# Two transformer blocks on one core: gate and value projections of the feed-forward networks in seven quarter products

## The chip, the cores and the metric

The kernel runs on one NeuronCore of a Trainium2 chip. The metric is the device time of one execution in microseconds (us). Lower is better.

## The reference, cut to what matters

```python
def _swiglu(x, w_gate, w_up, w_down):
    return (jax.nn.silu(x @ w_gate) * (x @ w_up)) @ w_down
```

The input has 512 tokens of 1024 features, in float32. Three such networks stand in the chain, each 1024 -> 2816 -> 1024: the first (f1) ahead of a block of token mixers, the second (f2) behind a cross attention, the third (f3) at the very end, behind a second block with self attention and a pooling mixer. Around them stand layer norms or RMS norms and linear layers. Nothing of what is computed changes; only the way in which `x @ w_gate` and `x @ w_up` are computed does.

## The kernel before

All activations lie transposed: 8 tiles of 128 features by 512 tokens (`res`, `ahi`, `alo`). Every large product is made of three products of the fp32r type: an operand is split in a part `hi` (a cast) and a rest `lo` (a subtraction), and w_hi x_hi + w_hi x_lo + w_lo x_hi is summed in one PSUM bank.

The weights come in blocks of 1024 x 128 (512 KB), one block per output tile of 128 features, numbered through the program. For each block: SyncE loads it in one of 4 slots of `wraw` (`load_block`, L361); ScalarE casts it to `whi` (`split_hi`, L369); GpSimd makes `wlo` = `wraw` - `whi` (`split_lo`, L379), or VectorE does for odd blocks of the linear layers; TensorE runs 24 matmuls of 512 columns (`multiply`: L409 and L410 in turn for the 8 slices of the inner dimension, then 8 of L413). The first two blocks of a phase run together, slice by slice, as their operand comes from the norm (`multiply_two`, L436, L437, L442). The splits run 3 blocks ahead of the product.

A network has 22 hidden tiles in parts of 8, 8 and 6. For each part the blocks alternate gate, value (44 in all), and 8 "down" blocks follow, whose results are added to `res` (`add_res`, L1196). For each hidden tile ScalarE applies silu to the gate bank (L791), VectorE multiplies with the value bank (L1185) and splits the result (cast L1188, subtraction L1190).

Each engine works through its own program in order; semaphores join them. In a network each engine's program takes block j: its own work on block j (ScalarE: silu; VectorE: the hidden tile; TensorE: the product), then its split of block j + 3 (`hi_stream`, `lo_stream`). The program of the gate and value blocks is a hardware loop over 4 blocks at a time; the rest is straight code. At the start of the token mixer ("in") SyncE waits for its first block, issues three loads of rows (L736), and then goes on with the weights from block 4. The constant masks and restart marks are loaded at the program's start (L708, L709).

Of the kernel before, what the change touches and what calls it, by code (L numbers as in the profile page):

```python
# [33 lines left out]
RAW = 4  # L56
SPLIT = 4
AHEAD = 3
MVAL = 4
# [53 lines left out]
def build(nc, A, out):  # L113
    ctx = ExitStack()
    with ctx:
# [60 lines left out]
        hhi = take("hhi", [P, max(PARTS), T], F32R)  # L176
        hlo = take("hlo", [P, max(PARTS), T], F32R)
# [3 lines left out]
        take = region(WORK + 32 * KB)  # L181
# [17 lines left out]
        sgb = take("sgb", [P, 3, T])  # L199
        vn = cum  # L200
# [46 lines left out]
        assert ARENA >= WORK + 82 * KB, ARENA  # L247
# [55 lines left out]

        lo_ready = [sem(f"lo_ready{i}") for i in range(2)]
        block_done = sem("block_done")
        bank_free = sem("bank_free")
# [33 lines left out]
        def slot_of(ph, jj, n):  # L340
            return (ph.base + jj) % n

        def each_block(eng, ph, step):


            loops = (ph.n - 4) // 4
            done = 0
            if loops >= 2:
                with eng.Fori(0, loops) as i:
                    for jj in range(4):  # L350
                        step(i, jj)
                done = 4 * loops
            for j in range(done, ph.n):
                step(0, j)

        def load_block(eng, ph, i, jj):
            eng.wait_ge(lo_ready[slot_of(ph, jj, 2)], (ph.base + jj) // 2 + 1 + 2 * i)
            src = ph.src(2 * i + jj // 2, jj % 2) if ph.kind == "up" else ph.src(jj)
            slot = slot_of(ph, jj, RAW)
            dst = wraw[:, slot, 0:ph.K * P].rearrange("p (k f) -> p k f", f=P)  # L360
            eng.dma_start(dst, src).then_inc(raw_ready[slot], 16)  # L361

        def split_hi(eng, ph, i, jj):
            b = ph.base + jj + 4 * i
            n = ph.K * P
            slot, raw = slot_of(ph, jj, SPLIT), slot_of(ph, jj, RAW)
            eng.wait_ge(raw_ready[raw], 16 * ((ph.base + jj) // RAW + 1) + 16 * i)
            eng.wait_ge(block_done, b + 1)
            eng.copy(whi[:, slot, 0:n], wraw[:, raw, 0:n]).then_inc(hi_ready, 1)  # L369

        def split_lo(eng, ph, i, jj):
            b = ph.base + jj + 4 * i
            n = ph.K * P
            slot, raw = slot_of(ph, jj, SPLIT), slot_of(ph, jj, RAW)
            even_odd = lo_ready[slot_of(ph, jj, 2)]
            if isinstance(i, int) and b >= 2 and lo_owner(b) != lo_owner(b - 2):
                eng.wait_ge(even_odd, RAW // 2 + b // 2)
            eng.wait_ge(hi_ready, b + 1)
            eng.tensor_tensor(wlo[:, slot, 0:n], wraw[:, raw, 0:n], whi[:, slot, 0:n],  # L379
                              ALU.subtract).then_inc(even_odd, 1)  # L380

        def wait_lo(eng, ph, i, jj):
            eng.wait_ge(lo_ready[slot_of(ph, jj, 2)], RAW // 2 + (ph.base + jj) // 2 + 1 + 2 * i)

        def lo_owner(b):

            return DVE if b == 1 or (b % 2 and blocks[b][0].name in DVE_SPLITS) else POOL

        def ahead(split, eng, ph, i, jj, owner=None):

            if isinstance(i, int):
                b = ph.base + jj + AHEAD
                if b < len(blocks) and (owner is None or lo_owner(b) == owner):
                    split(eng, blocks[b][0], 0, blocks[b][1])
            elif owner != DVE:
                split(eng, ph, i, jj + AHEAD)

        def multiply(eng, ph, i, jj, xhi, xlo, width=T, ready=None):

            b = ph.base + jj + 4 * i  # L400
            slot = slot_of(ph, jj, SPLIT)
            o = bank[slot_of(ph, jj, RAW)][:, 0:width]
            eng.wait_ge(hi_ready, b + 1)
            eng.wait_ge(bank_free, b + 1)
            for k in range(ph.K):
                if ready is not None:
                    eng.wait_ge(*ready(k))
                w = whi[:, slot, k * P:(k + 1) * P]
                eng.matmul(o, w, xhi[:, k, :], start=(k == 0), stop=False)  # L409
                eng.matmul(o, w, xlo[:, k, :], start=False, stop=False)  # L410
            wait_lo(eng, ph, i, jj)
            for k in range(ph.K):
                mm = eng.matmul(o, wlo[:, slot, k * P:(k + 1) * P], xhi[:, k, :],  # L413
                                start=False, stop=(k == ph.K - 1))
            mm.then_inc(block_done, 1)

        def multiply_two(eng, ph, xhi, xlo, width, ready, before=None, order=None):

            eng.wait_ge(hi_ready, ph.base + 2)
            eng.wait_ge(bank_free, ph.base + 2)  # L420
            for j in range(2):
                wait_lo(eng, ph, 0, j)
            for n, k in enumerate(order or range(ph.K)):
# [9 lines left out]
                for j in range(2):  # L433
                    slot = slot_of(ph, j, SPLIT)
                    o = bank[slot_of(ph, j, RAW)][:, 0:width]
                    eng.matmul(o, whi[:, slot, k * P:(k + 1) * P], xhi[:, k, :], start=(n == 0), stop=False)  # L436
                    eng.matmul(o, wlo[:, slot, k * P:(k + 1) * P], xhi[:, k, :], start=False, stop=False)  # L437
                eng.wait_ge(*ready(n))
                for j in range(2):
                    slot = slot_of(ph, j, SPLIT)  # L440
                    o = bank[slot_of(ph, j, RAW)][:, 0:width]
                    mm = eng.matmul(o, whi[:, slot, k * P:(k + 1) * P], xlo[:, k, :], start=False, stop=(n == ph.K - 1))  # L442
# [3 lines left out]
        def bank_of(ph, jj):  # L446
            return bank[slot_of(ph, jj, RAW)]

        def wait_block(eng, ph, i, jj):
            eng.wait_ge(block_done, SPLIT + ph.base + jj + 4 * i + 1)  # L450

        DVE_SPLITS = ("out", "mk", "mv", "xq", "xo", "in2", "out2")


# [5 lines left out]
        POOL, DVE = 0, 1  # L460
        MAKERS = {"f1": [DVE] * KD, "in": [DVE] + [POOL] * (KD - 1), "out": [DVE, POOL] * (KD // 2), "xq": [DVE] * KD, "xo": [DVE] * KD,
                  "f2": [DVE] + [POOL] * (KD - 1), "in2": [DVE, POOL] * (KD // 2), "out2": [DVE] * KD, "f3": [DVE, POOL] * (KD // 2)}
        OPERAND = {"ln1": "in", "ln2": "xq", "ln3": "f2", "rms1": "in2", "rms2": "f3"}

# [17 lines left out]
        def steps_before(norm):  # L482
# [10 lines left out]
                                                     "spatial_loaded", "rows_loaded"))  # L493
        s_xT = sem("x_transposed")
# [187 lines left out]
        def _(sp):  # L682
# [6 lines left out]
            for j in range(2):  # L689
                load_block(sp, phases["f1_up0"], 0, j)  # L690
# [3 lines left out]
            for j in range(2, RAW):  # L694
                load_block(sp, phases["f1_up0"], 0, j)
# [12 lines left out]
            sp.dma_start(masks[:, :, :], A["c_masks"].rearrange("n p f -> p n f")).then_inc(s_const, 16)  # L708
# [1299 lines left out]
```

## Time and profile before

| | |
|---|---|
| median of 3 runs | 1805.58 us (1805.49 to 1806.31) |
| the profiled execution's span | 1803.8 us, 1.8 us below that median |
| TensorE matmuls busy | 1712.7 us, 95% |
| VectorE, ScalarE, GpSimd busy | 672.7, 586.4, 723.6 us |
| TensorE clock granted, mean | 0.982 of full speed |
| moved by DMA | 157.28 MB, 87 GB/s |

The execution's own time was not recorded apart from its span; the 1.8 us are what lies around the span when it is set against the median. Busy time counts an instruction from start to end; matmuls overlap each other (one takes 0.39 us, the next starts 0.227 us later), so it is the distance of starts that tells what one costs. An instruction of VectorE or GpSimd that must wait for a memory port counts as busy while it waits.

### The profile page before, as it was taken

What the parts mean: (1) busy time and instruction counts of PE and PEld (TensorE: products, weight loads), DVE (VectorE), ACT (ScalarE), POOL (GpSimd) and SP (SyncE); (2) the same over time, 40 slices, a digit from 0 to 9 for tenths busy, and PEclk for the clock granted to TensorE, in tenths of its full rate; (3) what the DMA queues carried; (4) which work ended last, traced back from release to release, by engine and by line L of the source; (5) the groups of instructions that cost most, each with busy time, mean ns of one, the idle gap of its engine ahead of it and who ended that gap; (6) DMA issues with size and microseconds to landing.
All of it is one profiled execution on the core that took longest, in us unless ns stands there. A gap on an engine that the chain in (4) does not pass through costs nothing.

```text
span 1803.8 us, 20265 instructions
## 1 busy us (share of the span) xinstructions
PE 1712.7 (95%) x7713; PEld 1376.7 (76%) x7713; DVE 672.7 (37%) x994; ACT 586.4 (33%) x808; POOL 723.6 (40%) x379
## 2 busy tenths in 40 slices
PE   8999999987999999998999999988989999999998
PEld 6888878766888788765888878865756788888886
DVE  3221211266676784345221111146675431112113
ACT  4222221254444553234321221235454332122120
POOL 3444443456454333113544443442230354344342
PEclk9999999998999999999999999998989999999999
DMA  7332333204122334211342333231110233333222
GB/s 211 93 108 81 107 101 91 83 29 130 49 59 59 107 116 129 82 47 47 96 144 85 101 94 93 78 108 35 47 47 22 72 105 105 94 93 104 83 79 73
DMA packets 302785, 157.28 MB, mean 87 GB/s; under 512 B 5129, under 2 KB 301178, under 8 KB 302714
## 3 DMA queue, kind: packets, MB, share of 16 engines
q1 hardware_dynamic: 302714, 156.32, 29.9%
q8 instruction: 46, 0.75, 0.2%
q14 instruction: 25, 0.20, 0.0%
HBM read 154.20 MB, written 2.10 MB: 87 GB/s over the span
## 4 chain that ended last, share of the span: by engine, by line
PE 84%; DVE 10%; ACT 3%; issue 2%; DMA 1%; POOL 0%; SPq 0%; DVEq 0%; POOLq 0%; ACTq 0%
PE bank L413 24%; PE bank L409 24%; PE bank L410 23%; PE bank L442 2%; PE bank L436 2%; PE bank L437 2%; DVE res L1236 1%; PE bank L1960 1%; DVE hlo L1190 1%; PE bank L1746 1%; DVE res L1235 1%; PE bank L1877 1%; PE bank L1948 1%; PE bank L1854 1%; ACT res L829 1%
## 5 line engine op out<-in xcount | busy, mean ns | idle before, releaser
L379 POOL TENSOR_TENSOR wlo<-wraw,whi 128x1024 fp32r<-128x1024 f32 (+1 forms) x256 | 610.3, 2395 | 943.6 <-ACT whi L369 943.6
L409 PE MATMUL bank<-ahi,whi 128*128 128x512 f32 x1440 | 566.7, 394 | 0.0
L410 PE MATMUL bank<-alo,whi 128*128 128x512 f32 x1440 | 561.9, 390 | 0.0
L369 ACT CAST whi<-wraw 128x1024 fp32r<-128x1024 f32 (+1 forms) x286 | 286.6, 1026 | 301.6 <-PE bank L413 272.7
L413 PE MATMUL bank<-ahi,wlo 128*128 128x512 f32 x1440 | 355.7, 389 | 0.0
L409 PEld LDWEIGHTS bank<-ahi,whi 128*128 128x128 f32 x1440 | 271.5, 189 | 57.8 <-issue 1.7
L410 PEld LDWEIGHTS bank<-alo,whi 128*128 128x128 f32 x1440 | 271.2, 188 | 57.6 <-issue 1.7
L413 PEld LDWEIGHTS bank<-ahi,wlo 128*128 128x128 f32 x1440 | 270.3, 188 | 56.1
L1185 DVE SCALAR_TENSOR_TENSOR hval<-gate,bank 128x512 f32<-128x512 f32 x66 | 45.4, 688 | 553.7 <-PE bank L413 539.8
L409 PE MATMUL bank<-hhi,whi 128*128 128x512 f32 x528 | 208.1, 394 | 8.7 <-DVE hlo L1190 8.7
L410 PE MATMUL bank<-hlo,whi 128*128 128x512 f32 x528 | 206.8, 392 | 0.0
L1196 DVE SCALAR_TENSOR_TENSOR res<-res,bank 128x512 f32<-128x512 f32 x96 | 66.0, 687 | 325.2 <-PE bank L413 301.8
L791 ACT ACTIVATE gate<-bank 128x512 f32<-128x512 f32 x66 | 39.6, 600 | 428.3 <-PE bank L413 428.2
L413 PE MATMUL bank<-hhi,wlo 128*128 128x512 f32 x528 | 132.6, 391 | 0.0
L409 PEld LDWEIGHTS bank<-hhi,whi 128*128 128x128 f32 x528 | 99.2, 188 | 33.4 <-DVE hlo L1190 12.1
L413 PEld LDWEIGHTS bank<-hhi,wlo 128*128 128x128 f32 x528 | 99.2, 188 | 21.7
L410 PEld LDWEIGHTS bank<-hlo,whi 128*128 128x128 f32 x528 | 99.2, 188 | 21.2
L436 PE MATMUL bank<-ahi,whi 128*128 128x512 f32 x144 | 61.6, 428 | 18.0 <-ACT ahi L828 11.1
L804 ACT ACTIVATE gate<-res 128x512 f32<-128x512 f32 x48 | 30.3, 632 | 130.9 <-DVE res L1196 130.6
L1190 DVE TENSOR_TENSOR hlo<-hval,hhi 128x512 f32 (+1 forms) x66 | 67.1, 1016 | 6.5
L437 PE MATMUL bank<-ahi,wlo 128*128 128x512 f32 x144 | 59.4, 412 | 0.0
L442 PE MATMUL bank<-alo,whi 128*128 128x512 f32 x144 | 48.2, 417 | 6.0 <-POOL alo L1070 3.8
(259 smaller groups left out, 1521.1 us busy)
## 6 DMA issues: line engine op xcount, KB each, us to landing
wraw<-in_ffn_w_gate SPq DMA_DIRECT2D x44, 512.0 KB, 3.8
wraw<-in_ffn_w_up SPq DMA_DIRECT2D x44, 512.0 KB, 3.8
wraw<-in_w_in SPq DMA_DIRECT2D x34, 512.0 KB, 3.8
wraw<-in_ffn_w_down SPq DMA_DIRECT2D x32, 512.0 KB, 4.3
wraw<-in_w_gate SPq DMA_DIRECT2D x22, 512.0 KB, 3.7
wraw<-in_w_up SPq DMA_DIRECT2D x22, 512.0 KB, 3.8
wraw<-in_w_out SPq DMA_DIRECT2D x16, 512.0 KB, 4.6
wraw<-in_w_down SPq DMA_DIRECT2D x16, 512.0 KB, 4.3
```

The lines of the kernel that those rows point to most:

```text
L369: eng.copy(whi[:, slot, 0:n], wraw[:, raw, 0:n]).then_inc(hi_ready, 1)
L379: eng.tensor_tensor(wlo[:, slot, 0:n], wraw[:, raw, 0:n], whi[:, slot, 0:n], ALU.subtract).then_inc(even_odd, 1)
L409: eng.matmul(o, w, xhi[:, k, :], start=(k == 0), stop=False)
L410: eng.matmul(o, w, xlo[:, k, :], start=False, stop=False)
L413: mm = eng.matmul(o, wlo[:, slot, k * P:(k + 1) * P], xhi[:, k, :], start=False, stop=(k == ph.K - 1))
L436: eng.matmul(o, whi[:, slot, k * P:(k + 1) * P], xhi[:, k, :], start=(n == 0), stop=False)
L437: eng.matmul(o, wlo[:, slot, k * P:(k + 1) * P], xhi[:, k, :], start=False, stop=False)
L442: mm = eng.matmul(o, whi[:, slot, k * P:(k + 1) * P], xlo[:, k, :], start=False, stop=(n == ph.K - 1))
L791: act.activation(gate[:, (t0 + jj // 2) % 2, :], bank_of(ph, jj)[:, :], ACT.Silu).then_inc(gate_done, 1)
L1185: dve.scalar_tensor_tensor(out=hval[:, slot, :], in0=gate[:, slot, :], scalar=scale, in1=bank_of(ph, jj)[:, :], op0=ALU.mult, op1=ALU.mult ...
L1190: dve.tensor_tensor(hlo[:, bass.ds(at, 1), :].rearrange("p a t -> p (a t)"), hval[:, slot, :], hhi[:, bass.ds(at, 1), :].rearrange("p a t ...
L1196: dve.scalar_tensor_tensor(out=res[:, j, :], in0=res[:, j, :], scalar=scale, in1=bank_of(ph, j)[:, :], op0=ALU.mult, op1=ALU.add).then_inc ...
```

## The change

For each gate and value pair of hidden tile (except the first two tiles of a network, `FIRST` = 4 blocks, which stay as they were: "plain") the two products are computed as one 2 x 2 block product: the inner dimension is split in even and odd slices (4 each), the tokens in two halves of 256, the output in gate and value. Seven products P1 to P7 of 12 matmuls with 256 columns take the place of 48 matmuls with 512. They need sums of weight blocks (T1 to T4, each 128 x 512) and, once a network, sums of operand quarters (`operand_sums`, `sum_hi`, `sum_lo`), all split in hi and lo as well. There are 60 such pairs ("units"): 6, 8 and 6 in the parts of a network.

What each engine does for one unit, in the new program's order (one round of `seven`, for unit u):

- TensorE: P6(u), P5(u), P1(u+1), P7(u), P2(u+1), P3(u), P4(u+1); each has waits in front (below).
- ScalarE: casts of T4 and T3 of u+1 (1024 wide), of T1 and T2 of u+1 (1024), copy of P6's bank (256), cast of the odd half of the value weights of u+1 (512), copies of P5(u) and P1(u+1) (256), cast of the gate block of u+2 (1024), copy of P7 (256), silu (512).
- VectorE: `lo` of the gate block of u+1 (1024), then for tile u-1 an addition (256) and the product, cast and subtraction as before (512 each), `lo` of T4/T3 and of T1/T2 of u+1 (1024 each), then two additions for u (256 and 512).
- GpSimd: `lo` of the odd half of the value weights of u+1 (512), then T1, T2, T4, T3 of u+2 (512 each).

The core of the diff (shortened; T1 to T4, g and v stand for views of the sum buffer and of the unit's two weight slots):

```diff
-RAW = 4
+RAW = 6
+FIRST = 4
+        wlo = sb("wlo", [P, RAW, KD * P], F32R, at=top[0] - RAW * KD * P * 4)   # in place of wraw
+        def weight_sums(eng, u):                       # GpSimd
+            wait_raw(eng, 2 * u); wait_raw(eng, 2 * u + 1)
+            wait_tail(eng, u, "P5")
+            eng.tensor_tensor(T1, even(v), even(g), ALU.subtract).then_inc(sum_ready, 1)
+            wait_tail(eng, u, "P6"); eng.wait_ge(sum_ready, SUM[u, "T1"])
+            eng.tensor_tensor(T2, odd(v), T1, ALU.subtract).then_inc(sum_ready, 1)
+            wait_tail(eng, u, "P4"); eng.wait_ge(sum_ready, SUM[u, "T2"])
+            eng.tensor_tensor(T4, odd(g), T2, ALU.subtract).then_inc(sum_ready, 1)
+            wait_tail(eng, u, "P7")
+            eng.tensor_tensor(T3, odd(v), even(v), ALU.subtract).then_inc(sum_ready, 1)
+        def seven(name, part, t0):                     # ScalarE
+            copy_p1(units[0], ...)
+            for u in units:
+                sums_hi_43(act, u + 1)                 # waits for T3(u+1)
+                sums_hi_12(act, u + 1)
+                copy_u2(u, tile)                       # waits for P6(u); P7(u) waits for it
+                up_hi(act, u + 1)
+                copy_p5(u, tile)
+                copy_p1(u + 1, tile + 1)
+                act_weights(act, 2 * u + 4)
+                copy_u3(u, tile)
+                silu_sum(u, tile)
+        for u in cycles(ph.name):                      # GpSimd
+            pool_weights(pool, 2 * u + 3)              # up_lo(u+1), waits for up_hi(u+1)
+            pool_weights(pool, 2 * u + 4)              # weight_sums(u+2)
+        for u in units:                                # VectorE
+            gate_lo(dve, u + 1)                        # waits for T4(u+1)
+            hidden_sum(u - 1, ...)                     # not for the first
+            sums_lo_43(dve, u + 1)
+            sums_lo_12(dve, u + 1)
+            add_u3(u, ...)                             # waits for P7(u)
+            add_p2_p4(u, ...)
+        if part == 0:                                  # VectorE, start of a network
+            for j in range(FIRST):
+                if j % 2: hidden(ph, j, t0, scale)
+                lo_stream(ph, j)                       # j = 2: gate_lo, sums_lo_43, sums_lo_12 of the first unit
+                if j in (1, 2): sum_lo(NETWORK[name], j - 1)
+        if part == 0:                                  # GpSimd, start of a network
+            for j in range(FIRST):
+                lo_stream(ph, j)                       # j = 1: weight_sums, j = 2: up_lo of the first unit
+                if j == 0: operand_sums(NETWORK[name], source)
+        def wait_banks(u):                             # TensorE, ahead of the first unit of a part
+            q = max(PLAIN[b] for b in PLAIN if b < 2 * u)
+            pe.wait_ge(bank_free, q + 1)
-            sp.dma_start(masks[:, :, :], ...).then_inc(s_const, 16)
-            sp.dma_start(restart[:, :], ...).then_inc(s_const, 16)
             wait_block(sp, phases["in"], 0)
+            sp.dma_start(masks[:, :, :], ...).then_inc(s_masks, 16)
+            sp.dma_start(restart[:, :], ...).then_inc(s_masks, 16)
```

The waits of the products: `lo` of the gate weights (P1, P2), of T1/T2 (P6, P5), of T4/T3 (P4, P7), of the value weights (P3), each ahead of the product's last four matmuls; and at the start P6 for the copy of P1, P7 for the copy of P6, P3 for the copy of P5. `bank_free` is raised for a plain pair by `hidden`, behind its multiplication, and for a down block by `add_res`. `wait_tail` waits for a product of the unit two back. The rope, pooling and count tables are loaded behind network f2 instead of within it. The hardware loops are gone, and the program is straight code throughout.

## Rows read from the trace of the kernel before

**Rows 1.** Cores, and the page's chain that ended last, by engine.
```profile
core 0: 1803.8 us, clock 0.982
PE 84%; DVE 10%; ACT 3%; issue 2%; DMA 1%; POOL 0%; SPq 0%; DVEq 0%; POOLq 0%; ACTq 0%
```
**Rows 2.** Chain in order of time, blocks of 512 columns: start us, us, what.
```profile
149.83 1.81 PE bank L413 x8
...
187.91 1.81 PE bank L413 x8
```
**Rows 3.** Timeline of TensorE's weight loads, phase with 256 columns: start us, us.
```profile
659.59 1.01 PEld L413 LDWEIGHTS bank<-mhi,wlo 128*128 128x128 f32 x8
662.41 1.01 PEld L413 LDWEIGHTS bank<-mhi,wlo 128*128 128x128 f32 x8
```
**Rows 4.** Groups by line and shape: count, busy us, mean ns, idle before.
```profile
L379 DVE TENSOR_TENSOR wlo<-wraw,whi 128x1024 fp32r<-128x1024 f32 x30 | 37.0, 1232 | 8.5 <-ACT whi L369 8.5
L1163 POOL TENSOR_TENSOR su<-pa,su 128x512 f32<-128x512 f32 x2 | 2.5, 1274 | 0.2
L1159 POOL TENSOR_TENSOR pa<-su 128x512 f32<-128x512 f32 x1 | 1.0, 1040 | 0.1
L862 ACT CAST ahi<-bank 128x512 fp32r<-128x512 f32 x8 | 4.8, 596 | 4.8 <-PE bank L1717 4.8
```
**Rows 5.** Timeline, one hidden tile on VectorE, GpSimd and ScalarE: start us, us.
```profile
80.09 0.69 DVE L1185 SCALAR_TENSOR_TENSOR hval<-gate,bank 128x512 f32<-128x512 f32 x1 [7.65 <-PE bank L413]
81.47 0.69 DVE L1190 TENSOR_TENSOR hlo<-hval,hhi 128x512 f32 x1
86.98 4.76 POOL L379 TENSOR_TENSOR wlo<-wraw,whi 128x1024 fp32r<-128x1024 f32 x2 [6.03 <-ACT whi L369]
85.86 1.99 ACT L369 CAST whi<-wraw 128x1024 fp32r<-128x1024 f32 x2
```
**Rows 6.** Timeline, VectorE and GpSimd both with work waiting.
```profile
602.24 1.80 DVE L1439 TENSOR_TENSOR alo<-mu,ahi 128x512 fp32r<-128x512 f32 x1
603.96 1.79 DVE L1439 TENSOR_TENSOR alo<-mq,ahi 128x512 fp32r<-128x512 f32 x1
601.73 3.47 POOL L1127 TENSOR_TENSOR alo<-mq,ahi 128x512 fp32r<-128x512 f32 x2
```
**Rows 7.** Timeline, a GpSimd subtraction free, and one just behind VectorE's.
```profile
1276.09 2.37 POOL L379 TENSOR_TENSOR wlo<-wraw,whi 128x1024 fp32r<-128x1024 f32 x1 [13.30 <-ACT whi L369]
1285.77 3.34 POOL L379 TENSOR_TENSOR wlo<-wraw,whi 128x1024 fp32r<-128x1024 f32 x1 [7.32 <-ACT whi L369]
1285.63 1.23 DVE L379 TENSOR_TENSOR wlo<-wraw,whi 128x1024 fp32r<-128x1024 f32 x1
```
**Rows 8.** Timeline, first network: block 2 on TensorE, split of block 3.
```profile
25.33 0.39 PE L409 MATMUL bank<-ahi,whi 128*128 128x512 f32 x1
28.27 2.54 POOL L379 TENSOR_TENSOR wlo<-wraw,whi 128x1024 fp32r<-128x1024 f32 x1 [7.86 <-ACT whi L369]
```
**Rows 9.** Windows of 4 us: PE busy us, granted clock, DMA share, GB/s; one timeline row.
```profile
236.00:240.00 4.00, 3.01 (x14) 1.00 0.76 225
...
412.00:416.00 4.00, 4.00 (x19) 1.00 1.17 286
...
437.66 3.67 PE L1746 MATMUL bank<-qt,kt 128*128 128x64 f32 x16 [11.51 <-DVE kt L1319]
440.00:444.00 4.00, 4.00 (x14) 0.50 0.17 50
444.00:448.00 4.00, 4.00 (x14) 0.74 0.39 115
```
**Rows 10.** Chain at the mixer's start; DMA issues: KB each, us to landing.
```profile
405.51 6.58 DMA wraw<-in_w_in
masks<-in_c_masks SPq DMA_DIRECT2D x1, 576.0 KB, 4.3
restart<-in_c_restart SPq DMA_DIRECT2D x1, 256.0 KB, 5.9
```

More of the change, by code:

```diff
@@ L199, in build @@
         sgb = take("sgb", [P, 3, T])
+        masks = take("masks", [P, len(LEVELS) + 1, P], I32)
+        restart = take("restart", [P, T])
         vn = cum
@@ L337, in linker @@
             return link
[L340 to L361, printed above, removed]
@@ L382, in wait_lo, with fast @@
-        def wait_lo(eng, ph, i, jj):
-            eng.wait_ge(lo_ready[slot_of(ph, jj, 2)], RAW // 2 + (ph.base + jj) // 2 + 1 + 2 * i)
+        POOL, DVE = 0, 1
+        DVE_SPLITS = ("out", "mk", "mv", "xq", "xo", "in2", "out2")
+        def fast(b):
+            ph, j = blocks[b]
+            return ph.kind == "up" and (not ph.name.endswith("_up0") or j >= FIRST)
         def lo_owner(b):
             return DVE if b == 1 or (b % 2 and blocks[b][0].name in DVE_SPLITS) else POOL
[L389 to L404, printed above, removed]
+        PLAIN = {}
+        UNIT = {}
+        BEFORE = {}
+        HI, LO, SUM, DONE = {}, {}, {}, {}
+        for b in range(len(blocks)):
+            if not fast(b):
+                PLAIN[b] = len(PLAIN)
+                HI[b] = len(HI) + 1
+                own = (lo_pool, lo_dve)[lo_owner(b)]
+                LO[b] = own, 1 + sum(x[0] is own for x in LO.values())
+            elif b % 2 == 0:
+                u = b // 2
+                BEFORE[u] = max((v for v in UNIT if v % 2 == u % 2), default=None)
+                UNIT[u] = len(UNIT)
+                HI[u, "gate"] = len(HI) + 1
+                for n, name in enumerate(("T1", "T2", "T4", "T3")):
+                    SUM[u, name] = 4 * UNIT[u] + n + 1
+            else:
+                u = b // 2
+                for name in ("T43", "T12", "up"):
+                    HI[u, name] = len(HI) + 1
+                LO[u, "up"] = lo_pool, 1 + sum(x[0] is lo_pool for x in LO.values())
+                for name in ("gate", "T43", "T12"):
+                    LO[u, name] = lo_dve, 1 + sum(x[0] is lo_dve for x in LO.values())
@@ new lines, in cycles, with plain @@
+        def cycles(name):
+            ph = phases[name]
+            return [b // 2 for b in range(ph.base, ph.base + ph.n, 2) if fast(b)]
+        for u in UNIT:
+            for name in ([] if u - 1 in UNIT else ["P1", "P2", "P4"]):
+                DONE[u, name] = len(DONE) + 1
+            for name, v in (("P6", u), ("P5", u), ("P1", u + 1), ("P7", u), ("P2", u + 1), ("P3", u), ("P4", u + 1)):
+                if v in UNIT:
+                    DONE[v, name] = len(DONE) + 1
+        def plain(ph, j):
+            return PLAIN[ph.base + j]
@@ L1637, in _ @@
             norm_tail("rms2")
[L1638 removed]
+            ffn("f3", "rms2", 1.0, 1.0, None)
         @block.tensor
@@ L1674, in ffn @@
                         multiply_two(pe, ph, ahi, alo, T, made(name), before)
[L1675 to L1682 removed]
+                        for j in range(2, FIRST):
+                            multiply(pe, ph, j, ahi, alo)
+                    seven(name, part)
                     if once and part == 0:
```

654 lines of the change are left out of this document (479 added, 175 removed).

## The prediction

> **What bounds the kernel now.** I first read the clock and the end chain [rows 1]: TensorE holds 84% of the chain at a clock of 0.982, so what is taken from its stream in the networks shortens the time, as long as nothing else becomes later. Next, what TensorE's stream costs. Eight blocks of 24 matmuls lie between the two starts of [rows 2]: 38.08 / 7 = 5.44 us per block (seven steps), 227 ns per matmul of 512 columns. In the phase with 256 columns the same 24 matmuls take 2.82 us [rows 3], 118 ns each: half the columns cost 52% of the time. A gate and value pair costs 2 x 5.44 = 10.88 us. Last, how busy the others are in such a pair: ScalarE 0.60 + 1.99 us, VectorE about 2.1 us from product to subtraction, GpSimd 4.76 us [rows 5]. None is near 10.88.
>
> **TensorE's term.** Seven products of 12 matmuls are 84 x 118 ns = 9.90 us in place of 10.88. The 60 pairs could gain 0.98 us each, 59 us in all, if TensorE sets the pace. Straight code feeds it fast enough: [rows 3] are straight code at the same rate of instructions. A rule speaks against this term. The Trainium skill (TensorE: Matmul & The Clock Gate, Back-to-back issue gap) states 81 ns sustained for 128 columns and 131 ns for 512; read between these, 256 would be 98 ns, and a unit would cost 8.2 us against 6.3, a loss. The trace disagrees at both sizes (118 and 227 ns), and the sum goes by the trace.
>
> **The other engines' term.** Prices: a subtraction of two SBUF tensors of 1024 is 1.23 us on VectorE, one of 512 0.69; on GpSimd 2.38 (half of 4.76) and 1.27, or 1.04 where both inputs are one tensor [rows 4, 5]. ScalarE takes 1.99 for two of 1024 and 0.60 for 512; 256 is not shown, an estimate by proportion is 0.36.
> These two engines don't run side by side. Where both have work waiting they alternate: VectorE's subtractions of 512 start 1.72 us apart and GpSimd's two take 3.47 [rows 6], against 0.69 and 1.27 alone. One of 1024 of VectorE's in front of GpSimd's makes that 3.34 instead of 2.37 [rows 7]. So inside a busy run of GpSimd a VectorE operation adds 0.97 us (1024) or 0.45 us (512).
> In a unit GpSimd and ScalarE now form a loop: up_lo(u+1), T1, T2, T4, T3 of u+2 on GpSimd; ScalarE then casts these sums (two of 1024), copies P6 and casts the value half, and only behind that can up_lo(u+2) start. Its length: 5 x 1.27 plus two waits on its own results, some 0.1 each, is 6.55; ScalarE's 1.90 + 0.36 + 0.55, with 0.07 us of signal on both sides, is 2.95. That is 9.5 us, already TensorE's 9.9. While GpSimd pauses for ScalarE, VectorE does the gate's rest (1.2), the addition (0.4) and most of the hidden tile (2.1); this fills the pause with some 0.7 us over, so the last subtraction adds 0.45, and the two remaining ones of 1024 (T4/T3 and T1/T2) fall in GpSimd's run and add 2 x 0.97. The loop is 11.9 us; with T1 and T3 at the price of one tensor 11.4. I take **11.7 us per unit**, where TensorE needs 9.9. The bounds of this unknown: 9.9 below (nothing added, TensorE's pace), 12.6 above (full durations added, see the rivals). What is late next is TensorE itself: P1 waits for the gate's rest and P7 for the copy behind the casts, some 1.8 us a unit. A gap of 1 us left the clock at 1.00 (the window from 236 us in [rows 9]).
>
> **The start of a network.** The first product of units must wait for all earlier banks, and the last of these is freed by the second tile's multiplication on VectorE. In VectorE's new order this comes behind the two `sum_lo` (2048 wide) and the first unit's three subtractions. Times from the end of the first two blocks, 25.33 us in [rows 8]: GpSimd's split of block 3 ends at 5.5 (28.27 + 2.54); its two operand sums of 1024 to 10.2; T1 to T4 with VectorE's first 2048 (2.2) among them to 17.5; ScalarE's cast 18.6; then on VectorE, alternating with GpSimd's up_lo, 1.1 + 1.1 + 1.2 + 2.2 to 24.4, and the multiplication to 25.1. TensorE has finished its four plain blocks at 10.9 and stands for 14.3 us. The bounds are 12 and 16, by whether up_lo and T1 slip in between. After 11.5 us without work TensorE comes back at half speed, and the clock rises some 9 us later, between 444 and 448 us [rows 9]; so P1, P2 and P4 take 2.83 each. From there: first six products done at 37.9; P6's copy and the cast let up_lo start at 36.2, the sums of the second next unit are ready at 42.8. For the last tile three loops later, plus 2.5 us of ScalarE and 8 products (11.3): part 0 ends at 42.8 + 3 x 11.7 + 13.8 = 91.7, against 14 x 5.44 = 76.2 before: **+15.5**.
>
> **The other parts.** Here the first unit is prepared during the down blocks. TensorE waits for the last `add_res` (0.85), ends P6 at 6.5, and the third unit's sums are ready at 13.7. Part 1 (8 tiles): 13.7 + 5 x 11.7 + 13.8 = 86.0, against 87.0: **-1.0**. Part 2 (6 tiles): 13.7 + 3 x 11.7 + 13.8 = 62.6, against 65.3: **-2.7**. At each part's end the hidden tile has one addition more ahead of the down block that waits for it: 0.5 x 3 = **+1.5**. A network: 15.5 - 1.0 - 2.7 + 1.5 = +13.3; three: **+40**.
>
> **What moves.** The masks (now 512 KB) and restart marks (256 KB) leave the program's start, where blocks of weights hide them (nothing gained: TensorE there waits for the input), for the start of the token mixer, on SyncE's queue ahead of block 4's load. That load is on the end chain for 6.58 us [rows 10]. The nearest prices are 4.3 and 5.9 us to landing, but both share the 16 engines with it, so the bounds are 1 us (two issues) and 10; by bytes, at the 286 GB/s of the window from 412 us [rows 9], 0.77 MB are 2.7. I take **+3**. The later load of the tables is hidden by six down blocks of slots; without that cover it would cost some 5 us. Weight loads: 1 MB per 11.7 us, with 6 slots instead of 4, and about 4 us to landing: hidden. The operand sums' casts on ScalarE (2 x 1.95) lie beside GpSimd's work. Loops turned to straight code: 0.
>
> **The sum.** 1803.8 + 40 + 3 = 1846.8 for the execution; the median lies 1.8 above the span, so 1848.6; I say 1848 us. One microsecond of loop length is worth 3 x (3 + 5 + 3) = 33 us.
>
> **The rivals.**
> - *TensorE sets the pace* (the sharing costs little beside strided reads), the start's stall stays: part 0 is 37.9 + 36 x 1.415 = 88.8 (+12.6), part 1 80.1 (-6.9), part 2 60.3 (-5.0), ends +1.5: +2.2 a network, with the mixer +10: 1815 us. For it: the bare loop of 9.5 fits in 9.9. Against it: [rows 6, 7]. Chance 0.10.
> - *Faster than before*: the same and no stall at the start (VectorE reaches the multiplication of the second tile in time). Then a network gains 5.9 + 6.9 + 5.0 - 1.5 = 16.3 us, together -49 + 3: 1760 us. At TensorE's pace it turns positive where the start costs less than 15 us per network of the 18.5 that I work out (12.6 + 5.9). Against it stands VectorE's written order. With the start as it is, the loop alone can't do it. Chance 0.12, with all between it and no change.
> - *The loop is longer*: each VectorE operation adds its whole duration: 9.5 + 2 x 1.23 + 0.69 = 12.6 us, +0.9 x 33: 1878 us. For it: GpSimd's own 1.27 may also be longer with strided inputs; against it, the 1.72 of [rows 6] is less than 0.69 + 1.27. Chance 0.10. The Trainium skill (SBUF — State Buffer, SBUF: two separate sides) states this form, an exclusive lock held for the whole instruction; the trace agrees that one waits, and shows a smaller price.
> - *A matmul of 256 columns does not cost half* in this kernel's order: with 0.15 of 118 ns more each, +1.5 us a unit, but TensorE's slack covers it: no further than 1860. Chance 0.02, within the forecast's range.
> - *The change does not do its work* (each unit costs what the pair cost): start and mixer only, about 1830. Chance 0.01.
>
> **How the numbers follow.** The forecast (loop 10.9 to 12.2 us, start 12 to 16) has 0.65 and gives 1820 to 1868. The range must take in the first rival and the third, and leaves out the second: 1808 to 1877. This kernel's runs can tell 0.2% from no change, 3.6 us. Faster by more than that: the second rival and a little of the first, 0.13. Within it: 0.04. Slower: 0.83.
>
> **What would show it.** Right: two starts of P6 some 11.7 us apart in the middle of a part; GpSimd's idle time ended by ScalarE's cast of the value half; subtractions of GpSimd of about 1.7 to 2.3 us where they meet VectorE's; a gap of some 14 us on TensorE in front of the first unit, thrice, ended by VectorE's multiplication, and half a clock behind it; block 4 of the mixer landing some 3 us later. Wrong: units 9.9 us apart; no gap at the start; GpSimd's 512 at 1.3 us everywhere; or TensorE waiting for a DMA or for nothing that the profile shows.

## The result, and the profile after

The changed kernel takes 1874.26 us (median of 4 runs, 1872.54 to 1876.15) against 1805.67 us before (4 runs, 1805.49 to 1806.31): a ratio of 1.0374, 95% interval 1.0362 to 1.0387. It is 68.6 us slower. The forecast was 1848, with a range of 1808 to 1877; the measured time lies in that range, but above the band of 1820 to 1868 to which the prediction gave a chance of 0.65. The profiled execution took 1872.64 us, and its span is 65.8 us longer than that of before [rows 1].

Cores, and busy time with its share of the span:

```profile
core 0: 1869.6 us, clock 0.967
```
```profile
PE 1689.5 (90%) x9873; PEld 1449.1 (78%) x9873; DVE 1159.3 (62%) x1366; ACT 759.0 (41%) x1166; POOL 947.8 (51%) x565
```

TensorE has less to do and stands more; the mean clock fell from 0.982 to 0.967. VectorE's busy time rose from 672.7 to 1159.3 us, GpSimd's from 723.6 to 947.8. The three views that say where the time went are the waits, one unit on the three other engines, and the clock by windows. First the waits (engine, what it made, line, what it waited for: us in total, times, longest):

```profile
POOL wlo L473 <- ACT wtail L467: 223.9, 60, 10.2
DVE wlo L495 <- POOL tsum L487: 76.0, 48, 2.8
PE bank L2019 <- DVEq L1423: 38.6, 3, 12.9
PE bank L2019 <- ACT hval L965: 18.0, 30, 0.8
PE bank L570 <- DVE hid L1411: 15.3, 8, 2.5
PE bank L2019 <- DVE res L1489: 11.3, 6, 2.2
```

The last four lines are TensorE's largest waits in the networks; they add up to 83 us (38.6 + 18.0 + 15.3 + 11.3). Next, one unit in the middle of part 1 on GpSimd, and the pieces of ScalarE and VectorE beside it (timeline: start us, us):

```profile
201.51 1.64 POOL L473 TENSOR_TENSOR wlo<-wraw,wtail 128x512 fp32r<-128x512 f32 x1 [2.90 <-ACT wtail L467]
203.12 2.27 POOL L481 TENSOR_TENSOR tsum<-wraw 128x512 f32<-128x512 f32 x1
205.53 2.10 POOL L484 TENSOR_TENSOR tsum<-wraw,tsum 128x512 f32<-128x512 f32 x1
207.77 1.29 POOL L487 TENSOR_TENSOR tsum<-wraw,tsum 128x512 f32<-128x512 f32 x1
209.02 1.29 POOL L489 TENSOR_TENSOR tsum<-wraw 128x512 f32<-128x512 f32 x1
```
```profile
210.35 1.05 ACT L457 CAST wtail<-tsum 128x1024 fp32r<-128x1024 f32 x1 [2.27 <-POOL tsum L489]
211.30 1.04 ACT L462 CAST whi<-tsum 128x1024 fp32r<-128x1024 f32 x1
212.25 0.36 ACT L965 COPY hval<-bank 128x256 f32<-128x256 f32 x1
212.51 0.62 ACT L467 CAST wtail<-wraw 128x512 fp32r<-128x512 f32 x1
```
```profile
201.91 2.33 DVE L499 TENSOR_TENSOR tlo<-tsum,wtail 128x1024 fp32r<-128x1024 f32 x1
204.16 2.31 DVE L505 TENSOR_TENSOR tlo<-tsum,whi 128x1024 fp32r<-128x1024 f32 x1
```

This is the loop of the forecast, and it closes in 11.70 us: GpSimd's five operations, ScalarE's two casts of sums, its copy of P6 and the cast of the value half, then GpSimd again (the next L473 starts at 213.2). GpSimd's 512-wide operations take 2.27 and 2.10 where VectorE's subtractions L499 and L505 lie beside them, 1.29 where none does; and those subtractions take 2.3 instead of 1.2. In the steady middle of all nine parts the starts of L473 are 11.6 to 11.7 us apart; only the first three distances of a part differ from that (13.7 to 14.0 or 18.1 to 19.6, then 9.9, then 11.35 in most).

Now the ends of the parts. Inside the first down block of part 1 TensorE has gone through seven of the eight slices (248.47 to 251.84) and waits for the last hidden tile. Shown are this wait, and VectorE's work on that tile with GpSimd's splits of down blocks beside it:

```profile
254.31 0.50 PE L570 MATMUL bank<-hid,whi 128*128 128x512 f32 x1 [2.47 <-DVE hid L1411]
```
```profile
249.83 1.20 DVE L1445 SCALAR_TENSOR_TENSOR hval<-gate,hval 128x512 f32<-128x512 f32 x1 [0.37 <-ACT gate L977]
251.06 2.48 DVE L1409 CAST hid<-hval 128x512 fp32r<-128x512 f32 x1
253.57 0.69 DVE L1411 TENSOR_TENSOR hid<-hval,hid 128x512 fp32r<-128x512 f32 x1
```
```profile
245.22 5.25 POOL L436 TENSOR_TENSOR wlo<-wraw,whi 128x1024 fp32r<-128x1024 f32 x2 [3.69 <-ACT whi L431]
250.82 2.44 POOL L436 TENSOR_TENSOR wlo<-wraw,whi 128x1024 fp32r<-128x1024 f32 x1 [0.34 <-ACT whi L431]
```

In the kernel before, TensorE waits there too, but for about 1.0 us (at five of the six ends of parts 0 and 1):

```profile
237.46 0.51 PE L409 MATMUL bank<-hhi,whi 128*128 128x512 f32 x1 [0.99 <-DVE hlo L1190]
```

The cast at 251.06 takes 0.43 us in the loop. It ends at 253.5, just behind GpSimd's split (250.82 + 2.44 = 253.3). The windows (us; busy time of PE, PEld, DVE, ACT, POOL; granted clock; DMA share; GB/s) show what the gap does to the clock, here and at the end of part 0 of the second network, where TensorE stood for 2.46 us as well:

```profile
252.00:256.00 4.00, 1.69 (x6) 1.42 (x7) 2.23 (x2) 0.00 (x0) 1.25 (x1) 0.92 0.00 0
256.00:260.00 4.00, 4.00 (x13) 3.13 (x13) 0.69 (x1) 1.05 (x1) 0.67 (x1) 0.66 0.12 35
```
```profile
974.00:978.00 4.00, 4.00 (x18) 3.24 (x18) 0.69 (x1) 1.05 (x1) 0.45 (x1) 1.00 0.11 31
```

By phases the span's 65.8 us divide like this (lengths in us on TensorE's timeline; products: from the end of the first two blocks, or from P1, to the first down matmul; down: from there to the next part's P1):

| | before | after | change, three networks | forecast |
|---|---|---|---|---|
| part 0, products | 76.6, 76.2, 76.2 | 89.9, 89.7, 89.6 | +40.2 | +46.5 |
| part 1, products | 87.1, 87.1, 87.1 | 86.9, 87.0, 88.4 | +1.2 | -5.6 |
| part 2, products | 65.3, 65.3, 65.3 | 64.3, 64.4, 64.6 | -2.6 | -10.7 |
| down after parts 0 and 1 | 44.0, 45.25 x 5 | 46.2, 50.3, 49.1, 48.7, 50.9, 48.7 | +23.6 | +9.6 |
| start of the mixer | 212.0 | 214.3 | +2.3 | +3.0 |
| the rest | | | +1.1 | 0 |

The prediction counts a part from the end of the down blocks before it, so its -1.0 and -2.7 contain the wait in front of P1 (0.85 us, at six places). The table has that wait in the down phases, and the forecast's 6 x 0.85 = 5.1 us are moved there.

### The profile page after: what moved, and what is told of

Read it like the earlier page. It is cut to its first block and busy times, and to the rows that moved or that the text cites. A ratio compares the mean times of both kernels' runs of the same rounds, so it can differ in the third digit from the quotient of the medians.

```text
span 1869.6 us, 25221 instructions
## 1 busy us (share of the span) xinstructions
PE 1689.5 (90%) x9873; PEld 1449.1 (78%) x9873; DVE 1159.3 (62%) x1366; ACT 759.0 (41%) x1166; POOL 947.8 (51%) x565
## 3 DMA queue, kind: packets, MB, share of 16 engines
q8 instruction: 79, 1.29, 0.3%
## 5 line engine op out<-in xcount | busy, mean ns | idle before, releaser
L436 POOL TENSOR_TENSOR wlo<-wraw,whi 128x1024 fp32r<-128x1024 f32 (+1 forms) x136 | 337.9, 2488 | 537.6 <-ACT whi L431 537.6
L570 PE MATMUL bank<-hid,whi 128*128 128x512 f32 x528 | 209.5, 397 | 15.3 <-DVE hid L1411 15.3
L571 PE MATMUL bank<-hid,whi 128*128 128x512 f32 x528 | 207.8, 393 | 0.0
L473 POOL TENSOR_TENSOR wlo<-wraw,wtail 128x512 fp32r<-128x512 f32 x60 | 92.4, 1540 | 223.9 <-ACT wtail L467 223.9
L570 PE MATMUL bank<-ahi,whi 128*128 128x512 f32 x480 | 193.3, 403 | 0.4 <-ACT whi L431 0.4
L571 PE MATMUL bank<-alo,whi 128*128 128x512 f32 x480 | 188.4, 393 | 0.0
L2019 PE MATMUL bank<-ahi,whi 128*128 128x256 f32 x480 | 127.4, 296 | 49.9 <-DVEq L1423 38.6
L495 DVE TENSOR_TENSOR wlo<-wraw,whi 128x1024 fp32r<-128x1024 f32 x60 | 123.8, 2064 | 76.0 <-POOL tsum L487 76.0
L2019 PEld LDWEIGHTS bank<-ahi,whi 128*128 128x128 f32 x480 | 96.8, 202 | 53.8 <-DVEq L1423 39.9
L499 DVE TENSOR_TENSOR tlo<-tsum,wtail 128x1024 fp32r<-128x1024 f32 x60 | 125.5, 2091 | 15.3 <-ACT wtail L457 15.1
L574 PE MATMUL bank<-hid,wlo 128*128 128x512 f32 x528 | 135.0, 397 | 0.0
L505 DVE TENSOR_TENSOR tlo<-tsum,whi 128x1024 fp32r<-128x1024 f32 x60 | 133.8, 2231 | 0.0
L2020 PE MATMUL bank<-alo,whi 128*128 128x256 f32 x480 | 126.5, 294 | 0.0
L481 POOL TENSOR_TENSOR tsum<-wraw 128x512 f32<-128x512 f32 x60 | 115.6, 1927 | 7.6 <-issue 7.6
L574 PE MATMUL bank<-ahi,wlo 128*128 128x512 f32 x480 | 118.5, 389 | 0.0
```

The lines of the kernel that those rows point to most:

```text
L436: eng.tensor_tensor(wlo[:, b % RAW, 0:n], wraw[:, b % RAW, 0:n], whi[:, b % 4, 0:n], ALU.subtract).then_inc(LO[b][0], 1)
L473: eng.tensor_tensor(odd(wlo[:, v, :]), odd(wraw[:, v, :]), by_tile(wtail[:, u % 2, 0, :]), ALU.subtract).then_inc(lo_pool, 1)
L481: eng.tensor_tensor(by_tile(t[:, 0, :]), even(v), even(g), ALU.subtract).then_inc(sum_ready, 1)
L495: eng.tensor_tensor(wlo[:, b % RAW, :], wraw[:, b % RAW, :], whi[:, b % 4, :], ALU.subtract).then_inc(lo_dve, 1)
L499: eng.tensor_tensor(tlo[:, u % 2, 2:4, :], tsum[:, u % 2, 2:4, :], wtail[:, u % 2, 1:3, :], ALU.subtract).then_inc(lo_dve, 1)
L505: eng.tensor_tensor(tlo[:, u % 2, 0:2, :], tsum[:, u % 2, 0:2, :], whi[:, (2 * u + 1) % 4, :].rearrange("p (n f) -> p n f", n=2), ALU.subt ...
```

## The experiments

Eight kernels, with the kernel before run again beside them (medians 1805.79 to 1806.05 us). e1 to e4 and e7 start from the changed kernel, e5 and e6 from e4, e8 from e5.

**e1: ScalarE's casts of the sums behind its copy and its cast for GpSimd.**

```diff
-    sums_hi_43(act, u + 1); sums_hi_12(act, u + 1)
     copy_u2(u, tile)
     up_hi(act, u + 1)
+    sums_hi_43(act, u + 1); sums_hi_12(act, u + 1)
```

> Edit: on ScalarE the copy of P6 of a unit and the hi part of the up tile of the next one go ahead of the four casts of T4, T3, T2 and T1; nothing is added or left out. Theory A (the loop GpSimd up_lo and four sums, ScalarE casts, copy and cast, GpSimd sets the pace of 11.70 us per unit): the copy that GpSimd waits for comes two to four casts sooner, and what is left is the engines' own work: GpSimd's five sums 5 x 1.27 plus 2 x 1.3 of what VectorE holds it up, about 10.7 us per unit; 33 us less over the 33 steady units, about 1841. Rival B (TensorE's products set the pace, and the 11.70 is theirs): no change, 1874 within 3. Rival C (VectorE's subtractions of the lo parts now come late, since the casts that they read are later): the loop longer, 12 us or more per unit, 1884 or more.

Measured: 1895.69 us (1894.74 to 1896.62, 4 runs), ratio 1.0489 (1.0471 to 1.0506): 21 us slower than the changed kernel. The starts of L473 are 11.90 us apart. Timeline of TensorE in one unit:

```profile
201.72 0.74 PE L2022 MATMUL bank<-ahi,tlo 128*128 128x256 f32 x4 [0.89 <-DVE tlo L499]
203.95 0.74 PE L2022 MATMUL bank<-shi,tlo 128*128 128x256 f32 x4 [0.58 <-DVE tlo L505]
```

It went rival C's way, with a loop of 11.90 us instead of 12 or more. The casts came later, so VectorE's rests of T3/T4 and T1/T2 came later, TensorE waited for both, finished P6 later, and the copy of P6, now first in line on ScalarE, waited for TensorE. One loop was opened and another, through VectorE and TensorE, closed at 11.9. ScalarE's wait for TensorE in front of that copy rose from 20.8 to 62.4 us in all (18 times, up to 5.2). The loop itself accounts for some 7 of the 21 us (0.2 x 33); most of the rest is at the beginnings of the parts, where the first distance of two starts of L473 is 1.6 to 4.9 us longer than in the changed kernel. The order of the change was the better one, and the casts at its head are there for VectorE and TensorE.

**e2: the last hidden tile before the last splits of down blocks.**

```diff
     for u in cycles(ph.name):
+        if u + 1 not in UNIT:
+            pool.wait_ge(hidden_ready, part_tile0(ph.name) + PARTS[part])
         pool_weights(pool, 2 * u + 3)
```

> Edit: GpSimd waits for the last hidden tile of a part before it starts its last splits of the blocks of the down phase. Theory A (at the nine ends of the parts with units, VectorE's work on the last hidden tile is held up by these splits, TensorE stands 2.5 us and its clock then falls for the first down block): the gap goes to about 1.0 us, the granted clock stays at 1.00 and down block 0 takes 5.5 instead of 9.4 us where it did: 20 to 30 us less in all, 1844 to 1854. Rival B (the splits are then late themselves and TensorE waits for them in the down phase): the gap goes but block 0 or 1 waits for its lo part for as long, 1870 to 1880.

Measured: 1847.82 us (1845.25 to 1849.5, 4 runs), ratio 1.0227 (1.021 to 1.0244): 26.4 us less, theory A. The group of the down matmuls that take the hidden tiles in turn, on its page, next to that of the changed kernel (busy us, mean ns, idle before):

```profile
L570 PE MATMUL bank<-hid,whi 128*128 128x512 f32 x528 | 207.6, 393 | 1.4 <-DVE hid L1413 1.4
```
```profile
L570 PE MATMUL bank<-hid,whi 128*128 128x512 f32 x528 | 209.5, 397 | 15.3 <-DVE hid L1411 15.3
```

The waits fell by 13.9 us. By the starts of L473, the stretches from a part's last unit over the down phase to the next part's first unit are 17.6 us shorter over the six, and the first distances behind them 5.9 us (18.1 to 18.4 us each, where the changed kernel has 18.1, 19.6, 18.4, 19.5, 19.6 and 19.6); the rest is at the ends of the parts 2. About half of the gain is thus not the gap itself; a part of that is the clock, which in the changed kernel falls here and there behind this gap and behind the next one, in front of P1 (last section). GpSimd now waits 9.89 us for the hidden tile and splits two blocks in 4.78 us behind it, in time for the down phase.

**e3: at a network's start, the hidden tiles before the rests and the first sums.**

```diff
     for j in range(FIRST):
-        if j % 2:
-            hidden(ph, j, t0, scale)
+        if j in (1, 2):
+            hidden(ph, 2 * j - 1, t0, scale)
         lo_stream(ph, j)
```

> Edit: at a network's start VectorE makes the hidden tiles of the four plain tiles ahead of the lo parts and the first unit's sums of weights. Theory A (the wait for hidden(3) is what holds TensorE there for 12.9 us, and the first products cannot run much sooner anyway since their sums of weights are late): the gap of 12.9 us gets shorter or splits in several, with TensorE waiting for the lo parts of T4 and T3 instead; 2 to 5 us less per network, 1859 to 1868. Rival B (the wait alone costs it): 10 us or more less per network, 1844 or less. Rival C (the sums of weights come later by the two hidden tiles' 5 us and the gain is eaten): 1872 to 1880.

Measured: 1868.49 us (1866.21 to 1872.79, 4 runs), ratio 1.0334 (1.0317 to 1.0351), and a profiled span of 1871.0, not shorter than the 1869.6 of the changed kernel. TensorE's waits in the first start:

```profile
39.58 0.39 PE L2019 MATMUL bank<-ahi,whi 128*128 128x256 f32 x1 [2.46 <-DVEq L1423]
44.22 1.23 PE L2023 MATMUL bank<-ahi,wlo 128*128 128x256 f32 x4 [3.42 <-DVE wlo L495]
56.09 0.74 PE L2023 MATMUL bank<-ahi,wlo 128*128 128x256 f32 x4 [2.81 <-DVE wlo L495]
```

The gap of 12.88 became 2.46, and part 0 takes 89.2, 88.8 and 88.9 us instead of 89.9, 89.7 and 89.6: 0.7 to 0.9 per network. So TensorE's longest wait in the networks was worth less than 1 us here. Other waits have taken its place, 3.42 and 2.81 us for VectorE's rest of gate weights (L495), and the sums of weights for the third unit are ready only 0.6 to 0.9 us sooner than in the changed kernel, which is what the part gains. It is theory A in its direction, below its size: 2.4 of the 5.8 us between the medians are the edit's, and the rest stays open.

**e4: T1 to T4 made by VectorE** (behind its additions for unit u; GpSimd keeps `up_lo` alone).

The diff is shortened:

```diff
-            # GpSimd, even block: weight_sums(eng, b // 2)
+            # VectorE, even block: weight_sums(eng, b // 2)
...
-                    dve_weights(dve, 2 * u + 4)
                     add_u3(u, t0 + u - at0)
                     add_p2_p4(u, t0 + u - at0)
+                    dve_weights(dve, 2 * u + 4)
```

> Edit: the four sums of two weights of a unit, T1 to T4, are made by VectorE instead of GpSimd, behind the work on the finished banks of the unit before; nothing is left out. Theory A (the loop through GpSimd sets 11.70 us per unit): GpSimd keeps one sum of a unit and leaves the loop; VectorE then has about 9.9 us of work per unit beside TensorE's 9.9: 9.9 to 10.3 us per unit, 45 to 60 us less over the steady units, and fewer of the long gaps at the ends of parts, 1815 to 1830. Rival B (TensorE or ScalarE sets 11.70): 1874 within 5. Rival C (VectorE becomes the bound: its additions of finished banks come late): 11 us or more per unit, 1850 or more.

Measured: 1822.62 us (1820.06 to 1823.68, 4 runs), ratio 1.0081 (1.0063 to 1.0098): 51.6 us less. The starts of L473 are 10.53 to 10.55 us apart. One unit on VectorE:

```profile
199.01 0.67 DVE L1434 TENSOR_TENSOR gate<-gate,bank 128x512 f32<-128x512 f32 x1
199.61 0.68 DVE L481 TENSOR_TENSOR tsum<-wraw 128x512 f32<-128x512 f32 x1
...
202.40 1.22 DVE L495 TENSOR_TENSOR wlo<-wraw,whi 128x1024 fp32r<-128x1024 f32 x1
...
205.83 2.34 DVE L499 TENSOR_TENSOR tlo<-tsum,wtail 128x1024 fp32r<-128x1024 f32 x1
208.09 1.21 DVE L505 TENSOR_TENSOR tlo<-tsum,whi 128x1024 fp32r<-128x1024 f32 x1
```

The loop through GpSimd is gone, and VectorE is the next bound: it works 10.54 us in 10.54, without a gap, 1.1 of them because GpSimd's one operation lies beside L499. A sum costs VectorE 0.69 where it cost GpSimd 1.29 alone and 2.2 beside VectorE. TensorE's 9.9 were not reached; the forecast of this run (9.9 to 10.3) had left that 1.1 out.

**e5: e2, e3, e4 and the later loads in one kernel.**

> Edit: the sums on VectorE (as in e4), GpSimd's wait for the last hidden tile (e2), the hidden tiles first at a network's start (e3), and the masks' and restart's loads behind those of the mixer's blocks 4 and 5. Theory A (the parts are separate): e4 measured 51.6 us less, e2 26.4 and e3 up to 5.8, but in e4's profile the gap before the down phase is still 2.5 us with the clock kept at 1.00, so of e2's gain only the gap's 1.5 to 2 us at nine places is left, 13 to 18 us; e3 gives 2 to 20 us, since the start now waits only for the hidden tile; the loads 2.3: 1785 to 1805, most likely 1800, so faster than the kernel before by a little. Rival B (VectorE, with 10.54 us of work in 10.54 us per unit, bounds all of it and eats the gains at the starts): 1808 to 1820.

Measured: 1787.25 us (1786.74 to 1788.1, 4 runs), ratio 0.9897 (0.9881 to 0.9914): 1.0% faster than the kernel before, theory A, 13 us below what it called most likely. The unit is still 10.54. Against e4, in the second network: part 0 takes 80.2 instead of 84.0, the down phases 44.9 instead of 49.2 and 49.3, close to those before the change (45.2, 45.3). That is 4.3 us each, more than the gap alone, since in e4's trace the clock does fall behind three of its five gaps of 2.46 to 2.48 us (last section); the expectation had taken it to stay at 1.00. The order at the start, worth 0.7 to 0.9 per network in e3, is worth 3.8 here. My reading, which no run isolates, is that the slower loop hid it there.

**e6: as e4, with the gate's rest on GpSimd.** One lock, or two engines side by side?

The diff is shortened; GpSimd does this work behind `up_lo` of unit u + 1, and for the unit after that:

```diff
-    # VectorE: gate_lo(u + 1)   1.22 us
+    # GpSimd:  gate_lo(u + 2)
```

> Edit: as e4, and the lo part of the gate tile goes from VectorE (1.22 us alone) to GpSimd (2.4 us). Theory A (two-input operations of VectorE and GpSimd from SBUF go one at a time, as the 2.3 beside 1.2 us rows say): VectorE's work falls by 1.2 but its operations wait for the 2.4 on GpSimd; 11.0 to 12 us per unit, 15 to 40 us slower than e4, 1838 to 1862. Rival B (the engines run side by side and VectorE is merely full in e4): 9.9 to 10.0 us per unit by TensorE's pace, 18 us less than e4, about 1804.

Measured: 1846.12 us (2 runs), ratio 1.0222 (1.0201 to 1.0242): 23.5 us slower than e4, as theory A has it. The unit is 10.97 to 11.01 us (L474, the former L473):

```profile
205.31 2.71 POOL L496 TENSOR_TENSOR wlo<-wraw,whi 128x1024 fp32r<-128x1024 f32 x1 [6.09 <-DVE tsum L488]
208.67 1.54 POOL L474 TENSOR_TENSOR wlo<-wraw,wtail 128x512 fp32r<-128x512 f32 x1 [0.65 <-ACT wtail L468]
```
```profile
206.19 2.39 DVE L1447 SCALAR_TENSOR_TENSOR hval<-gate,hval 128x512 f32<-128x512 f32 x1
```

VectorE gave away 1.22 us; one of its other operations, 0.69 alone, now takes 2.39 beside GpSimd's 2.71. Work moved from VectorE to an idle GpSimd made the kernel slower.

**e7: the later loads alone**, on the changed kernel: the masks and restart marks behind the loads of the mixer's blocks 4 and 5.

> Edit: on the changed kernel, the masks' and the restart vector's loads are issued behind the loads of the mixer's blocks 4 and 5 instead of ahead of them; nothing else. Theory A (they hold up block 4's load): the mixer's first phase is 2 to 3 us shorter, 212 instead of 214.3, about 1872. Rival B (that phase got longer by something else): 214.3 stays, 1874.

Measured: 1866.43 us (2 runs, 1864.25 and 1868.62), ratio 1.0334 (1.0313 to 1.0355). The mixer's first phase takes 211.9 us, 2.4 less: theory A. The other 5 us are not the edit's: by the starts of L473, three distances around the starts of parts are shorter by 1.5 to 2.1 us each, in phases that the edit does not touch. In its first network the clock stays at 1.00 behind the gap of P1 (1.68 us long; window 298 to 302 us), where it is 0.71 in the changed kernel's profile (last section).

**e8: as e5, with GpSimd's operation moved beside VectorE's reads of PSUM.**

```diff
     def up_lo(eng, u):
         eng.wait_ge(hi_ready, HI[u, "up"])
-        eng.wait_ge(sum_ready, SUM[u, "T3"])
+        eng.wait_ge(*LO[u, "T12"])
```

> Edit: as e5, and GpSimd starts its one operation of a unit, the lo part of the up tile, only when VectorE has finished the lo parts of T1 and T2, so that it falls beside VectorE's two additions from PSUM (0.41 and 0.67 us) instead of beside a subtraction in SBUF, which took 2.33 us there and 1.22 alone. Theory A (VectorE's 10.54 us set the unit, 1.1 of them through this overlap, and operations that read PSUM are not held up): 9.45 to 9.9 us of VectorE's work per unit, so TensorE's 9.9 to 10.0 become the pace: 0.55 x 33 = 18 us less, about 1769. Rival B (an operation from PSUM is held up as well, or the 0.3 us left of GpSimd's operation hold up the next sum by as much): 10.5 per unit, 1787 as e5. Rival C (the lo part comes too late for P3 and TensorE waits): over 10.6 per unit, 1792 or more.

Measured: 1774.24 us (1773.45 to 1777.17, 5 runs), ratio 0.9824 (0.981 to 0.9837): 1.8% faster than the kernel before, 100 us faster than the change as it was made. The unit takes 9.93 to 9.95 us:

```profile
199.67 1.30 POOL L473 TENSOR_TENSOR wlo<-wraw,wtail 128x512 fp32r<-128x512 f32 x1 [8.64 <-DVE tlo L505]
```
```profile
197.17 1.22 DVE L499 TENSOR_TENSOR tlo<-tsum,wtail 128x1024 fp32r<-128x1024 f32 x1
198.31 1.22 DVE L505 TENSOR_TENSOR tlo<-tsum,whi 128x1024 fp32r<-128x1024 f32 x1
199.94 0.42 DVE L1433 TENSOR_TENSOR hval<-hval,bank 128x256 f32<-128x256 f32 x1 [0.41 <-ACT gate L975]
200.28 0.68 DVE L1438 TENSOR_TENSOR gate<-gate,bank 128x512 f32<-128x512 f32 x1
200.88 0.68 DVE L481 TENSOR_TENSOR tsum<-wraw 128x512 f32<-128x512 f32 x1
```

Theory A in its mechanism: L499 is back to 1.22, the two additions that read a bank take what they take alone (0.42 and 0.68) beside GpSimd's 1.30, and VectorE has slack again (0.41 us idle). TensorE sets the pace: 84 x 118 ns = 9.91. The gain is 13.0 us instead of 18, so the time is 1774 and not 1769: the beginnings of parts give some of it back (in the second network part 1 is 79.7 against 82.6, but part 2 59.8 against 60.3, where three units of 0.6 would give 1.8).

## Why the prediction was right

Its side, its mechanism and its loop held; the sum was 23 us short (1846.8 against a span of 1869.6), and the stated 1848 is 26 us below the median. In the prediction's own terms the beginnings of the networks were set 6 us too long, parts 1 and 2 together 21 us too short and the ends of parts 8 us too short. The range reached to 1877 to take in a longer loop (the third rival's 1878, which it just leaves out). The loop did not get longer, and the room for it was taken by the terms that were too short, so that the time still fell inside is in part luck.

- **TensorE's term** (9.9 us per unit instead of 10.88): right, shown by e8, where the unit takes 9.94 once nothing else is in the way. Part 1 then takes 79.7 us against 87.1 before.
- **The loop** at 11.7 us: measured 11.70. That it passes through GpSimd's sums is shown by e4 (10.54 without them). Its pieces hold too: a 512-wide operation on GpSimd costs 1.29 us bare (the cheaper 1.04 for T1 and T3 did not show), and VectorE's neighbours added 0.98, 0.81 and 0.35 us (2.27, 2.10 and 1.64 less 1.29), where the working had 0.97, 0.97 and 0.45. The 11.7 was chosen between 11.4 and 11.9; two small errors, in T1 and T3 and in the neighbours, nearly cancel.
- **The start** (+15.5 per network): measured +13.3, +13.5, +13.4. The stall was forecast at 14.3 us and is 12.88; TensorE comes back 23.9 us after the reference point, not 25.2. The working ran through this stall: P6 follows it, then GpSimd, and the third unit's sums at 42.8 us. They are ready at 39.5 to 39.8, and the last stretch of the part takes 14.8 to 15.3 instead of 13.8. But the stall is not the only thing that holds the part there: e3 took 10.4 of its 12.9 us away and shortened the part by 0.7 to 0.9, as much as it brought the third unit's sums forward; TensorE then waited for VectorE's rests instead. So the place from which the sum read the part's end was right.
- **The mis-sized term, first and larger**: "the third unit's sums are ready at 13.7", from which parts 1 and 2 are counted. By the prediction's own count, from the end of the down blocks, part 1 takes 89.4 us on average instead of 86.0, and part 2 66.3 instead of 62.6: 21 us over the six. The sums are ready at 15.5 to 17.0 (17 us in all), the loops between take what was forecast, and the last stretch takes 14.1 to 14.8 instead of 13.8 (4 us in all). Of the 17 us, 6 are the wait for the last `add_res`, 1.88 us on average instead of 0.85: that operation lies on VectorE behind two stretched subtractions of the next part's first unit.

```profile
158.58 2.30 DVE L505 TENSOR_TENSOR tlo<-tsum,whi 128x1024 fp32r<-128x1024 f32 x1
160.81 0.67 DVE L1489 SCALAR_TENSOR_TENSOR res<-res,bank 128x512 f32<-128x512 f32 x1
161.53 0.39 PE L2019 MATMUL bank<-ahi,whi 128*128 128x256 f32 x1 [1.82 <-DVE res L1489]
```

  In e4, where only one of the two is stretched, the wait is 0.78 at all six places. Another part is the clock, which fell behind four of these six waits (last section): the sums are ready at 16.8 to 17.0 there, and at 15.5 and 15.8 behind the other two.
- **The mis-sized term, second**: "at each part's end the hidden tile has one addition more ahead of the down block that waits for it: 0.5 x 3". The down phases grew by 23.6 us; without the waits in front of P1 (11.3) that is 12.3, where this term gave 4.5. The gaps themselves are 7.4 of it, and an estimate for the two falls of the clock, from the down phases of the table, is 3.4. What was missing: GpSimd now has its splits of down blocks waiting when the last hidden tile is made, and the same sharing that had been priced for the middle of the loop stretches that tile's operations from 0.69 and 0.43 to 1.20 and 2.48: TensorE stands 2.5 us instead of 1.0, and the clock fell behind two of the gaps. e2 takes this cause away and gains 26.4 us, with what follows from it: in e2 the clock also stays at 1.00 behind all six waits in front of P1, so its gain reaches into the first term.
- **The mixer's start**: +3 forecast, +2.3 measured, and e7 takes 2.4 of it back.
- **The rivals.** *TensorE sets the pace* failed for want of VectorE and GpSimd running side by side, which is what e6 shows directly. *Faster* failed as its counterargument had it, at both of its conditions; with the wait at the start cut to 3.6 us (e5), and then the unit at 9.94 as well (e8), the kernel is faster than before, by 18.8 and 31.6 us. *The longer loop* of 12.6 us did not come: 11.70.

## What to carry to other kernels

Before work is moved to engines that look idle, add up the operations of VectorE and GpSimd that read SBUF as if one engine did them; put what is left of GpSimd's beside VectorE's reads of PSUM. Price the same sharing at the ends of a stage too, where the tile that the next stage waits for is made while the splits for that stage are already due. And a long wait in the trace is not a price: of one of 12.9 us, 10.4 were taken away, and under 1 us was gained; in the kernel with the faster loop the same edit went with a gain of 3.8.

## What the runs showed of the hardware

**The clock after a short stand.** TensorE stood for 2.46 to 2.48 us at five ends of parts of the changed kernel. The granted clock fell behind two of them (0.66 in the window from 256 us) and stayed at 1.00 behind the other three. In e4, with five gaps as long, it fell behind three; it stayed at 1.00 behind the one at 244 us, but

```profile
950.00:954.00 4.00, 3.96 (x10) 3.18 (x11) 0.00 (x0) 0.00 (x0) 0.00 (x0) 0.57 0.00 0
1544.00:1548.00 4.00, 4.00 (x12) 3.08 (x12) 0.68 (x1) 0.63 (x1) 0.00 (x0) 0.58 0.00 0
```

are the windows behind those at 950 and 1543 us. The gaps in front of P1 can do it as well. In the changed kernel it fell behind four of six (1.88, 1.80, 1.75 and 1.85 us, at 298, 1152, 1623 and 1760 us) and stayed at 1.00 behind the other two (1.82 and 2.19, at 161 and 1017 us). Here is the one at 298 us:

```profile
298.00:302.00 4.00, 3.21 (x18) 3.21 (x19) 1.87 (x3) 0.95 (x2) 0.00 (x0) 0.71 0.46 134
```

In e2, behind six gaps of 1.81 to 2.12 us at the same places, it stayed at 1.00 each time. Behind five gaps of about 0.5 us (two of the changed kernel, three of e5) it stayed at 1.00. I had not priced this. By the down phases of the table a fall costs 1.6 to 1.8 us (50.3 against 48.7, 50.9 against 49.1), and by the first distances of L473 in front of P1 some 1.1 to 1.5 (19.5 to 19.6 against 18.1 and 18.4). As it comes now here and now there, it moves whole executions by several us, as between the changed kernel and e7. Why it comes at one gap and not at another equal one stays open, and so does why the gaps in front of P1 never brought it in e2.

**The shared port.** A subtraction of two SBUF tensors (1.22 us) took 2.34 in e4, where GpSimd's one operation beside it took 1.72; an operation of 0.69 took 2.39 (e6); and a cast with a single input, 0.43 in the loop, took 2.48 beside a split. Those that read a bank took their own 0.42 and 0.68 (e8). The Trainium skill (SBUF — State Buffer, Who interferes with whom) has the rule that a VectorE operation with two SBUF inputs and a GpSimd operation that reads SBUF exclude each other; e6 and e8 agree. It also says that the second one is blocked until the first is done. The rows of the loop agree, with a small overlap: from 203.15 us on the operations of the two engines end in turn, at 203.15 (L473), 204.24 (L499), 205.39 (L481), 206.47 (L505) and 207.63 (L484), so one of VectorE's adds 1.1 us where it takes 1.22 alone, and one of GpSimd's 1.15 where it takes 1.29.
